# Cross attention with raw queries: the norm weights in the keys, the head norm in the exponential's scale

### What does this kernel compute?

```python
def rmsnorm(x, g):
    xf = x.astype(jnp.float32)
    y = xf * lax.rsqrt(jnp.mean(xf * xf, axis=-1, keepdims=True) + EPS)
    return (y * g.astype(jnp.float32)).astype(x.dtype)

def cross_attn(h, mem_n, wq, wkv, wo, q_norm, k_norm):
    bsz, s, _ = h.shape
    q = rmsnorm((h @ wq).reshape(bsz, s, X_HEADS, X_HD), q_norm)      # X_HEADS 4, X_HD 128
    k, v = split_cols(mem_n @ wkv, (X_INNER, X_INNER))
    k = rmsnorm(k.reshape(bsz, MEM_LEN, X_HEADS, X_HD), k_norm)
    v = v.reshape(bsz, MEM_LEN, X_HEADS, X_HD)
    sc = jnp.einsum('bshd,bmhd->bhsm', q, k).astype(jnp.float32) * (X_HD ** -0.5)
    p = jax.nn.softmax(sc, axis=-1).astype(v.dtype)
    o = jnp.einsum('bhsm,bmhd->bshd', p, v).reshape(bsz, s, X_INNER)
    return o @ wo
```

### What does the change do?

The matrix product of the queries is written to `xq` as it comes out (times the row norm of the input), and no longer multiplied by its head norm and its norm weights. The product of the two norm weight vectors, `key_gain`, is made once and multiplied into the keys. The sums of squares of each head are taken with the squares as stationary operand and a column of ones as moving one, so that they stand as one column per head and block of 128 tokens, with the tokens on the partitions; the inverse root is worked out on those four columns for each group. It enters as the scale of the exponential and, negated, in the product that makes the bias from the row maximum. In layer 1 the scores of heads 0 and 1 are issued at tick 4 instead of 6, the order of the tail differs, and the scores of the heads 0 to 3 take the banks 2, 3, 1, 2. In layer 0 they keep banks 2 and 3.

```diff
+        def x_scores(layer, h):
+            return B[(2, 3, 1, 2)[h] if layer else 2 + h % 2]
+        def xq_sums(layer, j):
+            return B[0][:, 4 * j:4 * j + 4] if layer else B[5][:, 256 + 4 * j:260 + 4 * j]
...
 ScalarE, cross(layer)
-                                 scale=X_HD ** -0.5, bias=xmx[:, h, 2 + u:3 + u], accum_out=xmx[:, h, 4 + u:5 + u])
+                                 scale=xrq[:, 2 * h + u:2 * h + u + 1], bias=xmx[:, h, 2 + u:3 + u], accum_out=xmx[:, h, 4 + u:5 + u])
+                def scale(j):
+                    ni, cols4 = N_XQ[layer] + j, slice(4 * j, 4 * j + 4)
+                    act.wait_ge(n_ss, ni + 1)
+                    act.wait_ge(n_out, ni)
+                    tables(LN_EXP)
+                    link(f(xrq_log[:, cols4], xq_sums(layer, j), ACT.Ln, bias=eps_col, scale=1.0 / X_HD))
+                    f(xrq[:, cols4], xrq_log[:, cols4], ACT.Exp, scale=-0.5).then_inc(n_r, 1)
...
 ScalarE, common(layer)
-                    if layer and t == 6:
+                    if t in (3, 7):
+                        head_square(ni + t // 4, GROUP[XQ[layer]] + t // 4, xq_flat(t // 4), nsq[:])
+                    if t == 4:
+                        scale(0)
+                    if layer and t == 5:
                         exps(0)
                         exps(1)
-                    if t in (3, 7):
-                        head_square(ni + t // 4, GROUP[XQ[layer]] + t // 4, nraw[:], nsq[:])
-                    if t == 4:
-                        head_rstd(ni, HB[:], nr[:], X_HD)
...
                 else:
-                    head_rstd(ni + 1, HB[:], nr[:], X_HD)
+                    scale(1)
                     copy(1)
                     exps(2)
                     exps(3)
...
 VectorE, cross(layer)
-                    v.tensor_scalar(xmx[:, h, 2:4], xmx[:, h, 0:2], -(X_HD ** -0.5), None, ALU.mult).then_inc(xneg, 1)
+                    v.tensor_tensor(xmx[:, h, 2:4], xmx[:, h, 0:2], neg_xrq[:, 2 * h:2 * h + 2], ALU.mult).then_inc(xneg, 1)
+                def scale(j):
+                    ni, cols4 = N_XQ[layer] + j, slice(4 * j, 4 * j + 4)
+                    dve.wait_ge(n_r, ni + 1)
+                    link(refine(xrq[:, cols4], xrq_log[:, cols4], xq_sums(layer, j), X_HD))
+                    v.tensor_scalar(neg_xrq[:, cols4], xrq[:, cols4], -(X_HD ** -0.5), None, ALU.mult)
+                    v.tensor_scalar(xrq[:, cols4], xrq[:, cols4], X_HD ** -0.5, None, ALU.mult).then_inc(n_out, 1)
+                    dve.wait_ge(n_out, ni + 1)
...
 VectorE, common(layer)
-                    if t == 7:
-                        dve.wait_ge(n_out, ni + 1)
                     if t in (3, 7):
-                        evac_scaled(two(nraw[:]), 0, GROUP[XQ[layer]] + t // 4, XQ[layer] + t)
-                    if t == 5:
-                        head_norm(ni, nraw, nr, nsq, HB, xq[:, 0:2, :], "xq_norm", layer)
-                    if layer and t == 6:
+                        evac_scaled(xq[:, t // 4 * 2:t // 4 * 2 + 2, :], 0, GROUP[XQ[layer]] + t // 4, XQ[layer] + t)
+                    if t == 4:
+                        scale(0)
+                    if layer and t == 4:
                         negmax(0)
                         negmax(1)
-                    if layer and t == 7:
+                    if layer and t == 6:
                         norm(0)
+                        norm(1)
...
-                            head_norm(ni + 1, nraw, nr, nsq, HB, xq[:, 2:4, :], "xq_norm", layer)
+                            scale(1)
                             mem_quarter(1, 3)
...
                 else:
-                    norm(1)
+                    scale(1)
+                    negmax(2)
+                    negmax(3)
                     outp(0)
-                    head_norm(ni + 1, nraw, nr, nsq, HB, xq[:, 2:4, :], "xq_norm", layer)
-                    negmax(2)
                     outp(1)
-                    negmax(3)
                     norm(2)
                     norm(3)
...
 TensorE, cross(layer)
                     if h in (0, 2):
-                        pe.wait_ge(n_out, N_XQ[layer] + 1 + h // 2)
-                    if h >= 2:
-                        pe.wait_ge(xexp, 4 * layer + h - 1)
+                        pe.wait_ge(group_evac, GROUP[XQ[layer]] + 1 + h // 2)
+                    if h == 3 and layer:
+                        pe.wait_ge(xexp, 5)
+                    elif h >= 2 and not layer:
+                        pe.wait_ge(xexp, h - 1)
...
+                def sums(j):
+                    ni = N_XQ[layer] + j
+                    pe.wait_ge(n_sq, ni + 1)
+                    pe.wait_ge(n_out, ni)
+                    if layer and j == 0:
+                        pe.wait_ge(rstd_ready, S_PHASE["mix1"] + 1)
+                    for hh in range(2):
+                        for u in range(2):
+                            o = hh * TOK + u * P
+                            k = 2 * hh + u
+                            last = mm(xq_sums(layer, j)[:, k:k + 1], nsq[:, o:o + P], ones[:, 0:1], start=True, stop=True)
+                    last.then_inc(n_ss, 1)
...
 TensorE, common(layer)
                     if t == 4:
-                        head_ss(ni, nsq, HB)
-                    if layer and t == 6:
+                        sums(0)
+                    if layer and t == 4:
                         scores(0)
                         scores(1)
...
                 else:
-                    head_ss(ni + 1, nsq, HB)
+                    sums(1)
+                    scores(2)
+                    scores(3)
+                    turn(1)
                     pv(0)
-                    turn(1)
-                    scores(2)
                     pv(1)
-                    scores(3)
                     turn(2)
```

More of the change, by code:

```diff
@@ L294, in trunk @@
                 ost = sb("out_stage", [P, 2, TT, 256], scope=s5)
+        xcol = lp[:].rearrange("p a b -> p (a b)")
+        key_gain, xrq, neg_xrq, xrq_log = xcol[:, 64:66], xcol[:, 66:74], xcol[:, 74:82], xcol[:, 82:90]
         xk = [m[:, 0:1024].rearrange("p (h m) -> p h m", h=X_HEADS) for m in (kvm, kvm1)]
@@ L307, in wide, with xq_flat @@
             return SW[:, s:s + 2, :]
+        def x_scores(layer, h):
+            return B[(2, 3, 1, 2)[h] if layer else 2 + h % 2]
+        def xq_sums(layer, j):
+            return B[0][:, 4 * j:4 * j + 4] if layer else B[5][:, 256 + 4 * j:260 + 4 * j]
+        def xq_flat(j):
+            return xq[:, 2 * j:2 * j + 2, :].rearrange("p k c -> p (k c)")
         w_loaded = [sem(f"w_loaded{i}") for i in range(NRAW)]
@@ L705, in exps @@
                     for u in range(2):
-                        last = f(xp[:, h % 2, u * TOK:u * TOK + TOK], B[2 + h % 2][:, u * TOK:u * TOK + TOK], ACT.Exp,
-                                 scale=X_HD ** -0.5, bias=xmx[:, h, 2 + u:3 + u], accum_out=xmx[:, h, 4 + u:5 + u])
+                        last = f(xp[:, h % 2, u * TOK:u * TOK + TOK], x_scores(layer, h)[:, u * TOK:u * TOK + TOK], ACT.Exp,
+                                 scale=xrq[:, 2 * h + u:2 * h + u + 1], bias=xmx[:, h, 2 + u:3 + u], accum_out=xmx[:, h, 4 + u:5 + u])
                     last.then_inc(xexp, 1)
@@ L714, in copy @@
                     nc.scalar.copy(xpT[:, h % 2], B[4][:]).then_inc(xpt_copied, 1)
-                return exps, copy
+                def scale(j):
[5 more added lines that the diff above has]
+                    f(xrq[:, cols4], xrq_log[:, cols4], ACT.Exp, scale=-0.5).then_inc(n_r, 1)
+                return exps, copy, scale
             def common(layer):
@@ L736, in common @@
                 ni = N_XQ[layer]
-                HB = B[1 if layer else 5]
-                exps, copy = cross(layer)
+                exps, copy, scale = cross(layer)
                 for t in range(8):
                     split(XQ[layer] + t + AHEAD)
-                    if layer and t == 6:
+                    if t in (3, 7):
[3 more added lines that the diff above has]
+                    if layer and t == 5:
                         exps(0)
                         exps(1)
-                    if t in (3, 7):
-                        head_square(ni + t // 4, GROUP[XQ[layer]] + t // 4, nraw[:], nsq[:])
-                    if t == 4:
-                        head_rstd(ni, HB[:], nr[:], X_HD)
                     if layer and t == 7:
@@ L1192, in _ @@
                         gates(t)
+                    if p == 1 and t == 0:
+                        kq = lambda name: par[:, PCOL[name]:PCOL[name] + DEPTH]
+                        link(v.tensor_tensor(key_gain, kq("xq_norm"), kq("xk_norm"), ALU.mult))
                     if p == PAIRS - 1 and t >= 21:
@@ L1206, in mem_side, with head_norm @@
                 if t in (4, 8):
-                    head_norm(N_MEM[layer] + g - 1, n0, r, s, B[0], xk[layer][:, 2 * (g - 1):2 * g, :], "xk_norm", layer)
-            def head_norm(ni, src, r, s, bank, dst, gain, k):
```

(30 more changed lines are left out.)

### What does the profiler show before the change?

One profiled execution on the slowest core, in us unless ns is written; L12 is line 12 of the kernel. 1 busy time (PEld: TensorE's weight loads), 2 busy tenths in 40 slices (PEclk: granted clock), 3 DMA queues, 4 the chain that ended last, 5 costly groups with the idle time before them and its releaser, 6 DMA issues.

```text
span 2746.2 us, 46683 instructions
## 1 busy us (share of the span) xinstructions
PE 2634.7 (96%) x18488; PEld 2442.7 (89%) x18488; DVE 1763.8 (64%) x2497; ACT 1133.2 (41%) x1470; POOL 10.1 (0%) x18
## 2 busy tenths in 40 slices
PE   6898998999999999999999999999899999999999
PEld 5798898899898899889988998899788998899889
DVE  4666667665777764776477666665677647764774
ACT  2334444343444443444344344543344434443443
POOL 0000000000000000000000000000000000000000
PEclk8999999999999999999999999999899999999999
DMA  5343433355445556555555553345255665665554
GB/s 153 100 118 106 116 109 110 120 158 173 146 148 187 186 184 184 184 186 187 182 186 184 158 161 100 93 135 165 85 184 183 191 183 178 185 192 183 181 188 151
DMA packets 429635, 432.64 MB, mean 158 GB/s; under 512 B 15487, under 2 KB 427796, under 8 KB 429108
## 3 DMA queue, kind: packets, MB, share of 16 engines
q1 hardware_dynamic: 422832, 422.63, 50.0%
q0 software_dynamic: 1584, 5.40, 0.7%
q10 hardware_dynamic: 5076, 2.56, 0.3%
HBM read 428.44 MB, written 2.10 MB: 157 GB/s over the span
## 4 chain that ended last, share of the span: by engine, by line
PE 83%; DVE 9%; ACT 4%; issue 2%; DMA 1%; SPq 0%; POOL 0%; ACTq 0%; DVEq 0%
PE stream L1528 24%; PE stream L1513 13%; PE stream L1514 12%; PE stream L1515 12%; PE stream L1529 12%; DVE w_lo L900 2%; PE bank L1607 1%; PE bank L1548 1%; ACT w_hi L492 1%; ACT scores L837 1%; PE bank L1497 1%; PE stream L1607 1%; DMA cst<-in_consts 1%; DMA stage<-in_mem 1%; DVE k_buf L954 0%
## 5 line engine op out<-in xcount | busy, mean ns | idle before, releaser
L900 DVE TENSOR_TENSOR w_lo<-w_raw,w_hi 128x1024 fp32r<-128x1024 f32 x800 | 965.5, 1223 | 605.3 <-ACT w_hi L492 601.5
L492 ACT CAST w_hi<-w_raw 128x1024 fp32r<-128x1024 f32 x800 | 834.8, 1048 | 835.3 <-PE stream L1515 481.1
L1528 PE MATMUL stream<-h,w_hi 128*128 128x512 f32 x2816 | 995.6, 399 | 0.0
L1529 PE MATMUL stream<-h,w_lo 128*128 128x256 f32 x2816 | 790.9, 281 | 0.0
L1528 PEld LDWEIGHTS stream<-h,w_hi 128*128 128x128 f32 x2816 | 529.1, 188 | 131.9
L1513 PE MATMUL stream<-act,w_hi 128*128 128x256 f32 x2016 | 578.5, 287 | 1.0 <-DVE act L927 1.0
L1515 PE MATMUL stream<-act,w_lo 128*128 128x256 f32 x2016 | 571.5, 283 | 0.0
L1514 PE MATMUL stream<-act,w_hi 128*128 128x256 f32 x2016 | 571.4, 283 | 0.0
L1529 PEld LDWEIGHTS stream<-h,w_lo 128*128 128x128 f32 x2816 | 532.0, 189 | 0.1
L1513 PE MATMUL stream<-h,w_hi 128*128 128x256 f32 x1536 | 460.3, 300 | 2.9 <-DVE w_lo L900 2.9
L1514 PE MATMUL stream<-h,w_hi 128*128 128x256 f32 x1536 | 439.6, 286 | 0.0
(11 more groups left out here) (353 smaller groups left out, 1739.5 us busy)
## 6 DMA issues: line engine op xcount, KB each, us to landing
w_raw<-in_ffn_in_w SPq DMA_DIRECT2D x352, 512.0 KB, 4.5
w_raw<-in_ffn_out_w SPq DMA_DIRECT2D x176, 512.0 KB, 4.4
w_raw<-in_hyb_in_w SPq DMA_DIRECT2D x96, 512.0 KB, 3.8
w_raw<-in_swa_in_w SPq DMA_DIRECT2D x48, 512.0 KB, 3.6
w_raw<-in_xkv_w SPq DMA_DIRECT2D x32, 512.0 KB, 3.5
w_raw<-in_hyb_out_w SPq DMA_DIRECT2D x32, 512.0 KB, 3.5
w_raw<-in_swa_out_w SPq DMA_DIRECT2D x32, 512.0 KB, 3.5
w_raw<-in_xq_w SPq DMA_DIRECT2D x16, 512.0 KB, 3.5
```

The source lines that it names most:

```text
L492: nc.scalar.copy(whi[:, k], raw[:, n % NRAW]).then_inc(hi_split, 1)
L900: v.tensor_tensor(wlo[:, k], raw[:, n % NRAW], whi[:, k].bitcast(F32), ALU.subtract).then_inc(lo_split, 1)
L1528: mm(bank[:, m, :], whi[:, k, kk, w], h[:, kt, :, :], start=(q == 0 and kk == 0), stop=False, skip_group_check=True)
L1529: last = mm(bank[:, m, 0:TOK], wlo[:, k, kk, w], h[:, kt, 0, :], start=False, stop=(q == 3 and kk == len(kts) - 1), skip_group_check=True)
```

### What were the times without the change?

| | us |
|---|---|
| time, median of 3 runs | 2749.2 (2742.68 to 2750.34) |
| the profiled execution, its own time | 2747.97 |
| its span in the profile | 2746.2 |
| TensorE busy (share of the span) | 2634.7 (96%) |
| VectorE busy | 1763.8 (64%) |
| ScalarE busy | 1133.2 (41%) |
| chain that ended last, TensorE's share | 83% |
| chain that ended last, VectorE's share | 9% |
| chain that ended last, ScalarE's share | 4% |

### What did the forecast say?

TensorE was taken to bound the kernel almost everywhere, except layer 1's cross attention. Gains of 2.5 us before the tail, 5 in it and 2 in layer 0 sum to 9.5 us (0.35%): 2740 us, range 2732 to 2746.

### Faster or slower?

The edit hardly moved the run time (-0.25%).

The kernel with the change took 2738.5 us (median of 20 runs, 2733.4 to 2746.3); the kernel before took 2745.3 us in 20 runs beside it (2741.5 to 2750.3). The ratio is 0.9975, 95% interval 0.9967 to 0.9982: 6.8 us faster, between 4.9 and 9.1. That is clear of the noise, and about 0.25%.

The account below looks back on a forecast made before the run.

Parts of the forecast that it names:

- VectorE's prices: Query norm on VectorE, per query group: wide operations costing 2.8 us go, five small ones of about 1.0 us come.
- Layer 1 before the tail: Layer 1's cross attention, 16.4 us before the tail: 2.1 us of TensorE idle and about 0.4 of the sums go, 2.5 us.
- The tail: Layer 1 after the last query piece: shorter second norm, overlapped scores, early probabilities; some 17.5 us instead of 22.6, 5 us gained.
- Layer 0: Layer 0, 706 to 731 us, TensorE idle 4.9 us while VectorE is busy: shorter VectorE queue gains 2 us.
- The strongest way to a slower time: Layer 1's tail: in-order scores 2, 3 and old products wait behind second sums at low clock; about 2759 us; slower 0.03.
- the overlap of the scores of heads 2 and 3: Layer 1's tail: these scores run during the second norm; part of the tail's 5 us, no size of its own.
- the early probabilities: Layer 1's tail: probabilities of heads 0 and 1 ready on entry; part of the tail's 5 us, no size of its own.

### Why was the prediction right in its range and missed in two terms?

The main cause of the gain of 6.8 us: in layer 1 nothing else is left to stream between the queries and the output projection, so the norm of the queries stood bare in TensorE's path; its lighter form takes that wait away. TensorE waited 4.1 us for normed queries before and not at all after. With the lighter form alone, in the order of before, TensorE's waits from the first query group's evacuation to the last output split fell from 11.1 to 7.3 us, and the kernel took 2736.0 us. With the change in layer 1 alone the kernel took 2740.9 us, ratio 0.9978 (0.9967 to 0.9989), against 0.9975 for the whole change; in layer 0 alone, 0.9997 (0.9985 to 1.0008).

**The time.** I forecast 2740 us (2732 to 2746), and 2738.5 us was measured. But the forecast counted from 2749.2 us, the median of three runs, and twenty runs gave 2745.3. The change of time is what must be judged: 9.5 us forecast, 6.8 measured (4.9 to 9.1). That 2740 lies only 1.5 us from the result is in part luck: the start was 3.9 us too high and the gain 2.7 us too large, and the two errors cancel in part. I gave 0.62 to a gain over 0.3%, and the gain was 0.25%.

The stretches named below are cut at the same operations in each trace: "the tail" runs from the evacuation of the second query group to the last output split of layer 1, "the pieces" are the last four query pieces ahead of it, and layer 0 is counted from the mixer's row norm to that of the cross attention's result.

**VectorE's prices** held. I took 2.8 us for the removed operations and 1.0 for the five small ones. One small norm took 0.83 us, each operation 0.16 to 0.17.

**Layer 1 before the tail**, forecast 2.5 us: 2.2. The pieces took 16.32 or 16.33 us in three traces with the old form, and 14.13 or 14.14 in four with the new one.

**The tail**, forecast 5 us, from 22.6 to 17.5: mean of three traces each, 22.95 us old and 18.56 new, 4.4 us. In the one trace of the full change it is 3.0 us (22.56 to 19.59). My 17.5 us priced most operations at full speed. The granted clock of the tail was 0.68 in that trace, and 0.50 from 1944.4 us on, so that the products of the last two heads took 2.08 us each. With 47 matmuls of no use in the waits the clock stayed at 1.00 and the same tail took 15.2 us, 4.4 us less than in that trace and 3.4 us less than the mean of three. So the lower clock cost 3 to 4 us there, and my sum held too little of it. How low the clock falls differs between traces of one code (0.68, 0.75 and 0.81 in the new tail), so part of what a single trace shows as gain or loss there is the clock.

**The output projection**, forecast no change: 0.7 us in the mean (33.16 to 32.42), because in one of three traces it began at full clock, 31.14 instead of 33.0 us. That is not shown to be the change's work. Layer 1 in all: 7.5 us forecast, 7.3 measured as the mean of three traces each (72.43 to 65.11).

**Layer 0**, forecast 2 us: this is the step that failed. I saw TensorE wait 3.4 us for VectorE's split of the memory and priced the shorter queue. The load of the memory tokens into a single buffer stood right behind it. TensorE's wait for VectorE went from 3.4 us to nothing, and its wait for the load from 1.6 to 5.1. Layer 0 took 125.0 us after and 124.9 before. Mean of four traces new and two old: 124.1 against 124.7, 0.6 us, and the time of the change in layer 0 alone shows none. With two buffers for these tokens, so that the loads start earlier, layer 0 took 118.9 us with the new norm and 124.0 with the old: then the norm is worth 5.0 us. The whole kernel took 2729.4 us with both (4 runs) and 2743.0 with two buffers and the old norm.

The parts give 7.3 + 0.6 = 7.9 us, inside the interval of what was measured.

**The strongest way to a slower time**, that scores and products behind the second sums would cost more than is hidden, didn't come about. With the new arithmetic in the old order the kernel took 2736.0 us, ratio 0.9973 (0.9963 to 0.9982): the new order neither cost nor gained anything that the time shows. I had counted it as part of the gain (the overlap of the scores of heads 2 and 3, the early probabilities). Of the 4.8 us of TensorE's waits that went in pieces and tail (11.1 to 6.3), it made 1.0, and the arithmetic 3.8.

What the Trainium skill says bears on two of these points. "TensorE: Matmul & The Clock Gate", Part 1: The HAM clock gate, says that the clock has two levels, 1.2 and 2.4 GHz, and follows how busy TensorE has been of late; these traces agree, with 0.50 after the waits and 1.00 when the waits were filled. "DMA: Bandwidth & Descriptors", section Anatomy of one DMA, fits a load issued by GpSimd as 2.0 us plus its bytes over 436,000 per us, an estimate of 3.2 us for the 512 KB here; the measured median is 4.7 us beside the weight stream, and the measurement decides.

### What carries over to other kernels?

Where an engine's queue is taken off the path, look at what its wait had hidden: a wait of 1.6 us for a single-buffered load grew to 5.1 us as soon as VectorE was faster. A norm that is one number per row need not be multiplied into a wide tile ahead of a product; as the scale of a later operation it leaves the path, and that, not the order of the tail, made the gain. Where TensorE's work is broken by short waits, sum its operations at the price of the lower clock, or keep it at work: 47 useless matmuls made the tail 3.4 to 4.4 us shorter, though not the kernel's time by more than its noise.

### What did the runs show of the hardware that was not expected?

The MLP of each layer runs in loops of 16, 16 and 12 groups of columns. Each loop has one of two paces, to the hundredth: 11.31 or 11.09 us a group, with TensorE busy throughout and the granted clock at 1.00 in both. Windows of the same 7 groups in layer 1, kernel before and then kernel after:

```profile
2010.80:2090.00 79.20, 79.20 (x450) 68.65 (x449) 56.30 (x72) 34.68 (x39) 0.00 (x0) 1.00 0.60 188
```

```profile
2007.80:2085.50 77.70, 77.70 (x450) 67.94 (x449) 56.28 (x72) 34.41 (x39) 0.00 (x0) 1.00 0.62 194
```

Both hold 450 matmuls; 79.20 over 7 is 11.31, 77.70 over 7 is 11.10, so the same work takes 1.9% less. A loop of 16 groups at the quicker pace saves 3.4 us: layer 0's MLP took 757.39 us in the three traces with one such loop in it, and 760.80 us in the traces before and after. Of the six loops the trace of the kernel before has none at the quicker pace, that of after one, the others none to two, in different places although their code there is the same. So 3.4 of the 6.0 us between the spans of the two traces (2746.2 and 2740.2 us) are this pace and not the change. Layer 1's stretches gave 5.2 us, while the way up to the cross attention of layer 0 was 0.9 us longer after, and the stretch between the layers 1.6 us. What sets the pace stays open; it may be part of why one kernel's times spread over 7 to 14 us.
